# Moving the third tile's depthwise convolution to a later stage, and new lengths for the side work

## The diff under test

The input u of tile 3's convolution, and not its result, is kept (in DRAM, as before the result was), loaded again in the query stage of tile 2, and convolved there, in a third lane beside the queries and a delayed topk0. The convolution of tile 2 is spread over the whole item of z, cmp and att. The lengths of ada3, glu, z, topk1, sc, satt and of the team's z are new, and with them the factor.

```diff
@@ -320,10 +320,9 @@
     e.mod_a, e.mod_b = mods[:, 0], mods[:, 1]
     team = mods[:].rearrange("p o n -> p (o n)")
     e.eb_team = team[:, 0:2 * TOKENS].rearrange("p (a n) -> p a n", a=2)
-    e.convo3 = team[:, 0:4 * P].rearrange("p (c n) -> p c n", c=4)
-    after = 2 * TOKENS + 4 * (CK - 1 + P)
-    e.cu3 = team[:, 2 * TOKENS:after].rearrange("p (c n) -> p c n", c=4)
-    e.q3 = team[:, after:after + 4 * P]
+    e.u3 = team[:, 2 * TOKENS:2 * TOKENS + 4 * P].rearrange("p (c n) -> p c n", c=4)
+    e.q3 = team[:, 2 * TOKENS + 4 * P:2 * TOKENS + 8 * P]
+    e.cu3 = team[:, 0:4 * (CK - 1 + P)].rearrange("p (c n) -> p c n", c=4)
     e.h2 = e.sb("h2_rows", [P, 2, D])
     e.ysum = e.sb("y_half_sums", [P, D])
     x_odd = e.sb("odd_x_rows", [P, D])
...
@@ -436,13 +435,13 @@
 
 
 
-SLOTS_OF = {"ada1": (10, 10), "ada2": (14, 40), "ada3": (6, 3), "x": (4, 3), "glu": (18, 13), "z": (16, 10),
+SLOTS_OF = {"ada1": (10, 10), "ada2": (14, 40), "ada3": (6, 2), "x": (4, 3), "glu": (18, 10), "z": (16, 9.5),
             "conv": (43, 0), "cmp": (11, 5.5), "mix": (18, 10), "query0": (20, 11), "query1": (19, 12.5), "topk0": (31, 8),
-            "topk1": (31, 22), "sc": (42, 21), "satt": (90, 60)}
-
-
-CONV_SLOTS = (57, 38, 36, 120)
-TEAM_SLOTS = {"glu": (18, 14), "z": (38, 40), "cmp": (15, 8)}
+            "topk1": (31, 9), "sc": (42, 24), "satt": (90, 44)}
+
+
+CONV_SLOTS = (57, 83, 40, 120)
+TEAM_SLOTS = {"glu": (18, 14), "z": (38, 22), "cmp": (15, 8)}
 
 
 def size_of(name, i):
@@ -468,7 +467,7 @@
 
     def spread(items, i):
         n = next(n for n, item in enumerate(items) if item == ("z", i))
-        items[n:n + 2] = [[[("z", i), ("cmp", i), ("att", i)], [("conv", t) for t in ((i,) if i < LATE else (i, i + 1))]]]
+        items[n:n + 2] = [[[("z", i), ("cmp", i), ("att", i)], [("conv", i)]]]
         return items
 
     windows = [[("ada1", 0), ("x", 0), ("glu", 0), ("z", 0),
@@ -478,6 +477,7 @@
     windows.append(spread(chain(LATE, []), LATE))
     windows[-1][0][0][1:1] = [("x", i) for i in TEAM[1:]]
     i = PT - 1
+    windows[-1][-2:] = [[[("query0", LATE), ("query1", LATE)], [("gap", 20), ("topk0", LATE)], [("conv", i)]]]
     windows.append([("topk1", i - 1), ("att", i), ("mix", i), ("query0", i), [[("query1", i)], [("topk0", i)]]])
     windows.append([[[("sc", 0)], [("topk1", PT - 1)]], ("sc", 1),
                     [[("sc", 2), ("sc", 3), ("satt", PT)], [("conv", PT)]],
@@ -738,7 +738,7 @@
         prod.freed(pe, ("glu", LATE, 3, 0))
         out = prod.open(pe, ("new_u", i))
         for ct in range(4):
-            src = e.cu3[:, ct, P:] if i < PT else e.us[:, ct]
+            src = e.u3[:, ct, P - CK + 1:] if i < PT else e.us[:, ct]
             last = turn(out[0:src.shape[1], ct * P:(ct + 1) * P], src, ident)
         last.then_inc(prod.ready, 1)
 
@@ -973,10 +973,7 @@
 
     def mix(i):
         r = rows(i)
-        if i == PT - 1:
-            pe.wait_ge(e.s_ul, 16)
-        else:
-            pe.wait_ge(e.s_tap, 4 * CK * (i + 1))
+        pe.wait_ge(e.s_tap, 4 * CK * (i + 1))
         out = prod.open(pe, ("cv", i))
         for ct in range(4):
             last = turn(out[0:r, ct * P:(ct + 1) * P], e.convo[:, ct, 0:r], ident)
@@ -1772,28 +1769,29 @@
             prod.freed(dve, ("glu", i, ct, 1))
             out = prod.wait(dve, ("glu", i, ct, 0))
             for t in TEAM:
-                dst = e.cu[:, ct, CK - 1:] if t == LATE else e.cu3[:, ct, CK - 1:] if t < PT else e.us[:, ct]
+                dst = e.cu[:, ct, CK - 1:] if t == LATE else e.u3[:, ct] if t < PT else e.us[:, ct]
                 c = slice((t - LATE) * P, (t - LATE) * P + rows(t))
                 ins = vec.tensor_tensor(dst, out[:, c], e.eb_team[:, ct % 2, c], ALU.mult)
             ins.then_inc(prod.free(("glu", i, ct, 0)), 1)
 
     def conv(i):
         slots = size_of("conv", i)[0]
-        cu, convo = (e.cu, e.convo) if i != PT - 1 else (e.cu3, e.convo3)
+        cu = e.cu if i < PT - 1 else e.cu3
         w = e.col("conv").rearrange("p (c k) -> p c k", c=4)
         if i < LATE:
             prod.freed(dve, ("glu", i, 3))
         elif i == LATE:
             prod.freed(dve, ("glu", i, 3, 0))
         elif i < PT:
-            link(vec.tensor_copy(cu[:, :, 0:CK - 1], e.cu[:, :, P:]))
+            dve.wait_ge(e.s_ul, 16)
+            link(vec.tensor_copy(cu[:, :, 0:CK - 1], e.tail[:]))
         else:
             dve.wait_ge(e.s_hist, 16)
             link(vec.tensor_copy(e.cs[:, :, :, CK - 1:], e.us[:].rearrange("p c (b t) -> p c b t", b=NB)))
         for n in range(4 * CK):
             k, ct = n // 4, n % 4
             if i < PT:
-                out, src = convo[:, ct], cu[:, ct, k:k + P]
+                out, src = e.convo[:, ct], cu[:, ct, k:k + P]
             else:
                 out, src = e.convo[:, ct, 0:NS].rearrange("p (b t) -> p b t", b=NB), e.cs[:, ct, :, k:k + DT]
             if k == 0:
@@ -1805,7 +1803,7 @@
             if n < 4 * CK - 1:
                 for _ in range((n + 1) * slots // (4 * CK) - n * slots // (4 * CK)):
                     yield
-        if i < LATE:
+        if i < PT - 1:
             vec.tensor_copy(e.tail[:], e.cu[:, :, P:])
 
     def sums(i, cols, n):
@@ -2438,6 +2436,9 @@
         if key == ("wo", PT - 1, 3):
             prod.freed(sp, ("s2", PT - 1, H - 1))
             load_w1(0)
+        if key == ("pq", LATE, 3):
+            sp.wait_ge(e.s_h2, PT - 1)
+            sp.dma_start(e.cu3[:, :, CK - 1:], e.u_dram).then_inc(e.s_ul, 16)
         if key == ("pages", 0, 0):
             sp.wait_ge(e.s_pt, 16)
         if key == ("pages", 1, 0):
@@ -2455,8 +2456,7 @@
                 sp.dma_start(e.gate_dram, e.gates[PT][0:NS]).then_inc(e.s_gs, 16)
                 prod.freed(sp, ("q", PT - 1))
                 sp.dma_start(e.q_dram, e.q3).then_inc(e.s_spill, 16)
-                sp.wait_ge(e.s_tap, 4 * CK * PT)
-                sp.dma_start(e.conv_dram, e.convo3).then_inc(e.s_spill, 16)
+                sp.dma_start(e.u_dram, e.u3).then_inc(e.s_spill, 16)
                 sp.wait_ge(e.s_gs, 16)
                 for b in range(NB):
                     src = bass.AP(e.gate_dram.tensor, b * DT * 3 * H, [[3, H], [3 * H, DT], [1, 3]])
@@ -2465,8 +2465,7 @@
             if i == PT - 1:
                 prod.wait(sp, (score_parts(LATE)[-1][0], LATE, H - 1))
                 sp.dma_start(e.qT[:], e.q_dram).then_inc(e.s_ql, 16)
-                prod.wait(sp, ("cv", LATE))
-                sp.dma_start(e.convo[:], e.conv_dram).then_inc(e.s_ul, 16)
+                sp.wait_ge(e.s_tap, 4 * CK * PT)
             if i:
                 sp.wait_ge(e.s_h2, i)
             if i == PT:
...
```

More of the change, by code:

```diff
@@ L370, in memory @@
     e.q_dram = nc.dram_tensor("q_dram", [P, R * P], F32, kind="Internal").ap()
-    e.conv_dram = nc.dram_tensor("conv_dram", [P, 4, P], F32, kind="Internal").ap()
+    e.u_dram = nc.dram_tensor("u_dram", [P, 4, P], F32, kind="Internal").ap()
     e.gate_dram = nc.dram_tensor("gate_dram", [NS, 3 * H], F32, kind="Internal").ap()
@@ L2526, in build @@
         e.s_sig = e.sem("glu_sigmoid_ready")
-        e.s_spill = e.sem("queries_and_conv_out_spilled")
+        e.s_spill = e.sem("queries_and_u_spilled")
         e.s_ql = e.sem("queries_loaded_again")
-        e.s_ul = e.sem("conv_out_loaded_again")
+        e.s_ul = e.sem("u_loaded_again")
         e.s_uo = e.sem("new_conv_stored")
```

## The computation

```python
def conformer_conv(glu_in, hist, lp):
    u = glu_in[..., :CONV_WIDTH] * jax.nn.sigmoid(glu_in[..., CONV_WIDTH:])
    uh = jnp.concatenate([hist.astype(u.dtype), u], axis=1)
    y = lax.conv_general_dilated(uh, lp['conv_w'][:, None, :], window_strides=(1,), padding='VALID',
                                 dimension_numbers=('NWC', 'WIO', 'NWC'), feature_group_count=CONV_WIDTH)
    y = jax.nn.silu(layer_norm(y + lp['conv_b'], lp['conv_ln_g'], lp['conv_ln_b']))
    return y, uh[:, uh.shape[1] - (CONV_K - 1):]
...
    mix = jnp.concatenate([rms_norm(o_attn, lp['attn_out_norm']), o_conv * lp['conv_out_scale']], axis=-1) @ lp['w_out']
    x = x + gt1 * mix
    h2 = rms_norm(x, lp['norm2']) * (1 + sc2) + sh2
    x = x + gt2 * peer(h2, lp)
...
        u = eu[eidx]
        v = ev[eidx]
        a = jax.nn.gelu(jnp.einsum('td,thkd->thk', xb, u).astype(jnp.float32))
        return jnp.einsum('thk,thkd->td', (g * a).astype(v.dtype), v)
```

## The kernel as it stood

| | before |
|---|---|
| median of 3 runs | 2052.41 us (2050.75 to 2058.7) |
| profiled execution, own time | 2050.75 us |
| its span in the trace | 2048.7 us |
| TensorE busy | 1512.7 us (74%) |
| VectorE busy | 1234.6 us (60%) |
| ScalarE busy | 764.8 us (37%) |
| GpSimd busy | 713.2 us (35%) |
| DMA | 756.74 MB, mean 369 GB/s |

### Its profile

How to read it: one execution, slowest core, us unless ns; L and a number is a source line. 1 busy time by engine, 2 the same in 40 slices (tenths; PEclk the granted TensorE clock), 3 DMA queues, 4 the chain that set the end, 5 groups by cost and what they waited for, 6 DMA issues and landing times.

```text
span 2048.7 us, 28717 instructions
## 1 busy us (share of the span) xinstructions
PE 1512.7 (74%) x9679; PEld 866.2 (42%) x9679; DVE 1234.6 (60%) x3319; ACT 764.8 (37%) x2204; POOL 713.2 (35%) x611
## 2 busy tenths in 40 slices
PE   6766857678869997869568869598778656779533
PEld 4544734345536543446224446355444222336100
DVE  1143577794688887845986546875365535353754
ACT  2222144573255565732246542233122313231322
POOL 0850033342324353432443423244243332323532
PEclk7767879888979997889867879799898777777865
DMA  7865799999999998999999989899899999999996
GB/s 275 282 256 210 260 401 421 421 420 366 418 412 390 413 413 355 375 420 406 419 421 384 403 338 388 342 404 410 312 407 350 347 353 340 380 374 396 415 415 267
DMA packets 146486, 756.74 MB, mean 369 GB/s; under 512 B 16992, under 2 KB 52736, under 8 KB 60244
## 3 DMA queue, kind: packets, MB, share of 16 engines
q0 software_dynamic: 78336, 570.46, 68.5%
q1 hardware_dynamic: 68005, 184.46, 24.2%
HBM read 750.15 MB, written 9.29 MB: 371 GB/s over the span
## 4 chain that ended last, share of the span: by engine, by line
PE 40%; DMA 22%; DVE 18%; issue 7%; ACT 6%; SPq 5%; POOL 1%; POOLq 0%; ACTq 0%; DVEq 0%
PE bank L1214 13%; DMA expert_rows<-in_expert_uv,expert_index 11%; DVE expert_rows L2238 6%; PE bank L1018 5%; PE bank L1091 4%; PE bank L1002 3%; DMA weight_units<-in_w_ada_units 2%; SPq L2313 2%; PE bank L752 2%; SPq L2325 2%; PE bank L958 2%; DMA gate_or_shift_and_scale<-mod_dram 2%; PE bank L706 2%; DMA out_new_win_prompt<-prompt_keys_values 2%; PE bank L843 1%
## 5 line engine op out<-in xcount | busy, mean ns | idle before, releaser
L2282 POOL DMA_INDIRECT expert_rows<-in_expert_uv,expert_index x544 | 641.2, 1179 | 1247.2 <-PE bank L1214 996.4
L2238 DVE CUSTOM_DVE_ANT_0 expert_rows<-expert_rows,h_rows 128x1024 f32<-128x1024 f32 x544 | 659.8, 1222 | 336.1 <-DMA expert_rows<-in_expert_uv,expert_index 332.1
L1214 PE MATMUL bank<-expert_rows,weight_diagonals 64*64 64x512 f32 x4096 | 591.9, 704 | 108.8 <-ACT weight_diagonals L1674 101.9
L1658 ACT ACTIVATE group_gelu<-group_dots 128x2 f32<-128x2 f32 x272 | 55.0, 202 | 704.0 <-DVE group_dots L2238 703.5
L1214 PEld LDWEIGHTS bank<-expert_rows,weight_diagonals 64*64 64x64 f32 x4096 | 150.7, 151 | 387.0 <-issue 219.6
L1018 PEld LDWEIGHTS bank<-stage_room,weight_units 128*128 128x128 f32 x1280 | 158.5, 205 | 36.2 <-issue 29.5
L1018 PE MATMUL bank<-stage_room,weight_units 128*128 128x128 f32 (+1 forms) x1280 | 165.7, 291 | 3.6 <-ACT stage_room L1547 3.1
L1674 ACT ACTIVATE weight_diagonals<-consts_sb,group_weights 128x64 f32<-128x64 f32 (+1 forms) x544 | 157.9, 338 | 15.7
L1664 ACT ACTIVATE group_weights<-group_gelu,expert_gate 128x1 f32<-128x1 f32 x544 | 130.5, 287 | 9.4
L1091 PE MATMUL bank<-weight_units,prompt_bias 128*128 128x256 f32 x512 | 128.0, 401 | 0.0
L1091 PEld LDWEIGHTS bank<-weight_units,prompt_bias 128*128 128x128 f32 x512 | 97.8, 198 | 35.9 <-issue 23.5
(11 more groups left out here) (291 smaller groups left out, 1750.9 us busy)
## 6 DMA issues: line engine op xcount, KB each, us to landing
weight_units<-in_peer_q_units SPq DMA_DIRECT2D x40, 1024.0 KB
weight_units<-in_w_in_units SPq DMA_DIRECT2D x27, 1024.0 KB
weight_units<-in_w_ada_units SPq DMA_DIRECT2D x24, 1024.0 KB
weight_units<-in_w_out_units SPq DMA_DIRECT2D x20, 1024.0 KB
weight_units<-in_w_units SPq DMA_DIRECT2D x12, 1024.0 KB
expert_rows<-in_expert_uv,expert_index POOLq DMA_INDIRECT x544, 12.3
weight_units<-in_cmp_pages SPq DMA_DIRECT2D x128, 64.0 KB
gate_or_shift_and_scale<-mod_dram SPq DMA_DIRECT2D x12, 512.0 KB
```

Of the source, the lines that this page charges most:

```text
L1214: last = mm(e.bank[2 * a + c][o * HD:(o + 1) * HD, :], e.diag[ps, m % (NG * GR)], e.ring[ps, m % RING, cs], start=first, stop=final)
L1658: do(e.act_v[:, p], e.dots[:, p], ACT.Gelu_apprx_tanh).then_inc(e.s_gelu, 1)
L2238: vec.tensor_tensor_reduce(out=row, in0=row, in1=e.h2[:, i % 2], scale=1.0, scalar=0.0, op0=ALU.mult, op1=ALU.add, accum_out=e.dots[:, q % ...
L2282: pool.indirect_dma_start(e.ring[:, n % RING], None, e.io["expert_uv"], bass.IndirectOffsetOnAxis(ap=e.eidx[:, i % 2, j:j + 1], axis=0)).t ...
```

## Expected

The prediction took gathers (DMA) to bound the kernel while routed rows stream. Stage terms -22 - 4 + 17 + 40 - 30 + 24 gave +25 us, some 9 us taken back by the ring: 2068 us, range 2034 to 2098.

## Measured

Slower: a run takes 1.3% more time than it did.

| | before | after |
|---|---|---|
| median of 5 runs | 2052.41 us (2048.44 to 2058.7) | 2081.79 us (2067.8 to 2088.8) |
| ratio, 95% interval | | 1.0128 (1.0094 to 1.0162) |
| profiled execution, own time | 2050.75 us | 2075.98 us |
| its span | 2048.7 us | 2073.9 us |
| bytes moved by DMA | 756.74 MB | 756.74 MB |

The change makes the kernel slower by 1.3%. The ratio rests on 22 runs of the changed kernel, the medians on five.

The account below looks back on a forecast made before the run.

Parts of the forecast that it names:

- DMA bounds the stream of rows, so idle DMA is the account to keep: While routed rows stream, gathers set the pace at 2.5 us a row; only idle DMA can be won.
- The moved convolution makes query and topk1 of tile 2 bound by VectorE: Query and topk1 of tile 2: VectorE's 108 us busy, plus 42, less 10 rows at 1.22 us, is 138 us.
- It adds 42 us to VectorE (124 times 0.342 us): Query stage of tile 2: the moved convolution of tile 3, 124 taps at 0.342 us, costs VectorE 42 us.
- The stage grows from 131 to 148 us: Query and topk1 of tile 2: 138 us of VectorE plus part of the u reload, about 148 instead of 131.
- Part of the 14 us reload of u (the convolution's input) is waited for: Query and topk1 of tile 2: part of u's 14 us reload is waited for, within the 148 us forecast.
- Team z becomes bound by TensorE and gets 22 us shorter: Team z, 648 to 760 us: with 16 fewer rows TensorE needs 86 us, DMA 72; 90 us taken, 22 less.
- The rest of that item: What follows team z in its item was to give back about 4 us.
- Sc +40 us, satt -30: Sample tile: sc rises from 82 to 102 rows, +40 us after idle DMA is filled; satt falls 59 to 47, -30.
- First window and team glu: Rows added in the first window and team glu, at 2.5 us each, were to cost +12 us.
- mix, queries and the sample's end: Rows added in the mix, queries and the sample's end, at 2.5 us each, were to cost +12 us.
- Rows ahead in the ring take back 9 us in att of tile 3: Rows landing ahead in the ring during the VectorE stage were to take back some 9 us in att of tile 3.

## Looking back

### Why the prediction was right on the whole, and where its steps missed

The forecast was 2068 us, slower, in a range of 2034 to 2098; measured were 2081.8 us against 2052.4, a ratio of 1.0128 (1.0094 to 1.0162).

The names used here: team z is the projection that tiles 2 to 4 share; query and topk1 of tile 2 is the stage to which the convolution of tile 3 moved (below also the query stage); sc and satt are the two long stages of the sample tile; a tap is one of the 124 VectorE instructions of the convolution; the ring is the ten buffers into which routed rows land. Idle DMA is the length of a stage times one less its DMA share.

The main cause: the side work, as it is now spread, holds up the gathers. Idle DMA behind the index of the first routed row rose from 64 to 94 us, and the span from there from 1795 to 1823 us; span less idle DMA is 1730 us before and 1729 after. What raised it was taken apart in part.

- The moved convolution is one cause, and it is shown. Moved alone, with all lengths as before, it makes the kernel 0.71% slower, and the query stage takes 155.7 us at a DMA share of 0.90. With 119 of its 124 taps left out as well, that stage takes 133.5 us at 1.00, and the kernel is 0.57% faster than before (0.3% by the medians of all runs). As the taps' work is gone altogether there, this shows what starves DMA in the stage, and not what the same taps cost in their old place.
- The new lengths are the other cause. With them alone the kernel is 1.05% slower (0.46 to 1.64). Why is not shown, beyond the 17 us of idle DMA that they leave in team z.

The steps:

- **DMA bounds the stream of rows, so idle DMA is the account to keep.** Right: the share was 0.94 to 1.01 in six of the seven stages before, and span less idle DMA stays within 1723 to 1736 us in ten traces. The Trainium skill (Perfetto Trace Analysis, Optimization Strategy) says that where the most-contended engine changes over time, interleaving the regimes may help. This change did the reverse, and it cost time: the convolution went into a stage in which VectorE was already busy 110.8 of 133.6 us, and DMA, busy throughout it before, was idle there for 18.7 us.
- **The moved convolution makes query and topk1 of tile 2 bound by VectorE.** Right. VectorE waited 20 us for rows to land there before and never after, and taking the taps out brought DMA back.
- **It adds 42 us to VectorE (124 times 0.342 us).** Too much. Taking 119 taps out of the stage took 31.1 us off VectorE (142.7 to 111.6), 0.26 us a tap, because a tap's recorded 0.34 us overlaps the next tap's.
- **The stage grows from 131 to 148 us.** Missed: cut at the same events it took 133.6 us both times. The taps were cheaper, about 32 us instead of 42, and the stage lost 13 rows by its dot products where 10 were counted on (10 by its weighted sums). The loss lies in the fewer rows for the same time, which are paid for later.
- **Part of the 14 us reload of u (the convolution's input) is waited for.** It was, 8.5 us. With this wait kept and the taps gone the stage was full, so the wait alone starves nothing there. What it adds to the taps is not resolved: with the convolution moved alone and the wait 4.2 us shorter the kernel took 1.0068 times the time before (1.0035 to 1.0101) against 1.0071 (1.0035 to 1.0107) without that shortening.
- **Team z becomes bound by TensorE and gets 22 us shorter.** The bound was right (TensorE busy 83.2 of 88.3 us, DMA share 0.81). The size was not: 8.6 us, since the stretch it was read from held 14 us of the next stage, and 12 of the 16 rows left the stretch between the first and the last projection. Nor does that idle DMA add up simply: with team z's length alone put back, its 17 us of idle DMA vanished and the kernel was at 1.0152 times the time before, no gain over 1.0128. The rest of that item, cmp and att of tile 2, was to give back 4 us and gave 0.7.
- **Sc +40 us, satt -30.** Measured +35.3 and -16.3. Satt lost 11 rows, and its DMA share fell from 0.94 to 0.88: VectorE waited there 36.4 us for rows to land, after 71.5 before, and 57.6 us in its longest waits for the stage's own TensorE results, after 41.2. First window and team glu came to +10 (forecast +12), mix, queries and the sample's end to +5 (forecast +12).
- **Rows ahead in the ring take back 9 us in att of tile 3.** Wrong in sign: that stage took 3.5 us more, with DMA idle for 11.0 us, and it got 6 rows more by its dot products. The share was 0.60 in its first 16 us and 0.83 in 30 us later on, and GpSimd waited in both for TensorE to free buffers. So rows that had landed ahead were at hand, but the gathers behind them stood still.

So the total came out near by luck, because misses cancelled. In the two traces the span behind the first row's index grew by 28 us, where the terms make 16. They were too high by 17 us in the query stage, by 5 in sc and by 9 in the smaller stages, and too low by 13 in team z, 3 in cmp and att of tile 2, 14 in satt and 12 in att of tile 3.

What stays open is the part of the lengths. On top of the move they cost about 0.6% (1.0128 over 1.0071). Putting topk1 of tile 2 back alone made the kernel worse (1.0252), the sample's lengths alone did not help (1.0195), team z and topk1 together came to 1.0122 (1.0053 to 1.0190). None of the lengths tried carries it alone; those of ada3, glu and z were put back only with all the others. That the trouble is their balance under one common factor is argued, not shown.

### What to carry to other kernels

Where one resource bounds a stream, add up its idle time stage by stage, cut at the same events in both traces; a stage that keeps its length may still have lost, if less of the stream went through it. Side work belongs where its engine has slack. Under one common scale, rows put back into one stage are taken from all others: none of the four ways of putting lengths back made this kernel clearly faster, although the idle DMA of the stage itself fell. Price a run of short VectorE instructions by the pace of the run, not by the recorded length of one.

### What the runs showed of the hardware

A VectorE tap of 128x128 f32 is recorded with 0.348 us, but six in a row take 1.66 us, one start every 0.26 us, and leaving out 119 freed 0.26 us each. The Trainium skill (Perfetto Trace Analysis, Optimizing Scalar/DVE Operations) puts the data-access overhead of a VectorE instruction on SBUF at about 60 ns of engine time, and says that the profiled latency holds about twice that, as the write-acknowledgement half overlaps the next instruction. The runs agree on the overlap: here it is 0.348 less 0.26, about 0.09 us a tap.

One core's DMA moved 421 GB/s over the mix of tile 3 at a share of 1.01. The Trainium skill's table for one core (DMA: Bandwidth & Descriptors, Bandwidth) has 425 GB/s for a 16 MB transfer, and the trace comes near it with rows of 1.05 MB. The Trainium skill's 358 GB/s for HBM per core (Perfetto Trace Analysis, Engine Utilization) is a core's share when both cores of a pair use it, and one core alone can pull more; the 421 GB/s of this kernel on one core agree.
